# Norm statistics of a two-layer fp32 transformer step: squares added tile to tile on GpSimd before TensorE sums them over the partitions

## The diff under test

The squares go to four buffers in place of two. GpSimd adds squares of a group of tiles into the buffer of the group's first tile, and TensorE sums a group with one pair of matmuls. The second norm has two groups, tiles 0 to 6 and tile 7. The first norm of a layer (and the last norm) has five: (0, 1), (2, 3), (4, 5), 6 and 7; at a layer's end TensorE sums group 0 after "back" job 3 and group 1 after job 5, and the rest after job 7. The staging of the masks at the start moves to another place of the same scratch tile.

```diff
--- before.py
+++ after.py
@@ -266,6 +266,26 @@
 def n_keys(b, i):
     lo, hi_ = key_range(b, i)
     return hi_ - lo + (P if i < LT else 0)
+
+
+SQUARE_GROUPS = [((0, 1), (2, 3), (4, 5), (6,), (7,)), ((0, 1, 2, 3, 4, 5, 6), (7,))]
+SQUARE_IN = [(0, 1, 2, 3, 0, 1, 2, 3), (0, 1, 2, 1, 2, 1, 2, 3)]
+SQUARE_ADDS = [[(g[0], kt) for g in groups for kt in g[1:]] for groups in SQUARE_GROUPS]
+
+
+def groups_before(k, n):
+
+    return sum(len(g) for g in SQUARE_GROUPS[:k]) + n
+
+
+def adds_before(k, n):
+
+    return sum(len(a) for a in SQUARE_ADDS[:k]) + n
+
+
+def adds_upto(k, kt):
+
+    return adds_before(k, len([a for a in SQUARE_ADDS[k] if a[1] <= kt]))
 
 
 class Counted:
@@ -403,11 +423,11 @@
         hb = view(scr, 640, KT, P)
         ab = view(scr, 1664, 2, 2, P)
         sgb = view(scr, 2176, 2, 2 * P)
-        nsq = view(scr, 0, 2, T)
+        squares = [view(scr, at, T) for at in (0, 640, 3840, 4480)]
         rs = view(scr, 1280, T)
         xn = view(scr, 1920, 2, T)
         lbraw = view(scr, 0, DEPTH, 2 * BW)
-        mraw = view(scr, 4096, 2 * LEVELS, HD)
+        mraw = view(scr, 1920, 2 * LEVELS, HD)
 
 
         ada_sums = [view(o[:, :, :].rearrange("p a t -> p (a t)"), 4 * P * n, 2, 2 * P) for n in range(2)]
@@ -473,7 +493,8 @@
         ada_full = counted("ada_full", N_ADA, HEAD_PAIRS)
         ada_out = counted("ada_out", N_ADA, HEAD_PAIRS)
         sq_ready = counted("sq_ready", 2 * KT)
-        sq_used = counted("sq_used", 2 * KT)
+        sq_used = counted("sq_used", sum(len(g) for g in SQUARE_GROUPS))
+        sq_added = counted("sq_added", sum(len(SQUARE_ADDS[k]) for k in range(2)))
         rs_ready = counted("rs_ready", 2)
         xn_ready = counted("xn_ready", 2 * KT)
         h_ready = counted("h_ready", 2 * KT)
@@ -651,13 +672,18 @@
                 pair = x_ // 2
                 return view(ring[:, pair % RING, :], (x_ % 2) * UNIT, KT, P)
 
-            def stats(l, k):
-
-                for kt in range(KT):
-                    pe.wait_ge(sq_ready.sem, sq_ready.at(l, k * KT + kt + 1))
+            def stats(l, k, groups=None):
+
+                all_ = SQUARE_GROUPS[k]
+                for n in groups if groups is not None else range(len(all_)):
+                    g = all_[n]
+                    if len(g) > 1:
+                        pe.wait_ge(sq_added.sem, sq_added.at(l, adds_upto(k, g[-1])))
+                    else:
+                        pe.wait_ge(sq_ready.sem, sq_ready.at(l, k * KT + g[0] + 1))
                     for b, lo, hi_ in ((4, 0, LAT), (5, LAT, T)):
-                        mm = pe.matmul(ps[:, b, 0:hi_ - lo], c("ones"), nsq[:, kt % 2, lo:hi_],
-                                       start=(kt == 0), stop=(kt == KT - 1))
+                        mm = pe.matmul(ps[:, b, 0:hi_ - lo], c("ones"), squares[SQUARE_IN[k][g[0]]][:, lo:hi_],
+                                       start=(n == 0), stop=(n == len(all_) - 1))
                     mm.then_inc(sq_used.sem, 1)
 
             def product(dst, w, src, n_k):
@@ -846,6 +872,8 @@
                         for q in range(N_ADA):
                             if summed_at(q) + 1 == NB * KT + j.arg:
                                 modulation(l, q)
+                    if j.kind == "back" and j.arg in (3, 5):
+                        stats(l + 1, 0, (j.arg // 2 - 1,))
 
             def modulation(l, q):
 
@@ -1089,7 +1117,7 @@
                     run_job(l, START["moe"] + k, j, NBLK - 1)
                 arrived_pairs |= seen
                 run_part(l, "back")
-                stats(l + 1, 0)
+                stats(l + 1, 0, (2, 3, 4))
 
 
         @block.scalar
@@ -1115,10 +1143,12 @@
                         act.wait_ge(*out_of(l, job_at("out", "out", kt)))
                     else:
                         act.wait_ge(*out_of(l, kt - KT))
-                    if kt >= 2:
-                        act.wait_ge(sq_used.sem, sq_used.at(l, k * KT + kt - 1))
-                    act.activation(nsq[:, kt % 2, :], x[:, kt, :], ACT.Square).then_inc(sq_ready.sem, 1)
-                act.wait_ge(sq_used.sem, sq_used.at(l, (k + 1) * KT))
+                    if k == 0 and kt >= 4:
+                        act.wait_ge(sq_used.sem, sq_used.at(l, groups_before(k, kt // 2 - 1)))
+                    if k == 1 and 3 <= kt < 7:
+                        act.wait_ge(sq_added.sem, sq_added.at(l, adds_upto(k, kt - 2)))
+                    act.activation(squares[SQUARE_IN[k][kt]], x[:, kt, :], ACT.Square).then_inc(sq_ready.sem, 1)
+                act.wait_ge(sq_used.sem, sq_used.at(l, groups_before(k + 1, 0)))
                 act.activation(rs, banks(4, 2)[:, 0:T], ACT.Ln, bias=eps[:, 0:1], scale=1.0 / D).then_inc(*own.step())
                 act.wait_ge(*own.last)
                 act.activation(rs, rs, ACT.Exp, scale=-0.5).then_inc(*own.tell(rs_ready, rs_ready.at(l, k + 1)))
@@ -1924,6 +1954,16 @@
             def at_place(i):
                 return bass.IndirectOffsetOnAxis(ap=place_row[:, i:i + 1], axis=0)
 
+            def add_squares(l, k):
+
+                for n, (first_, kt) in enumerate(SQUARE_ADDS[k]):
+                    pool.wait_ge(sq_ready.sem, sq_ready.at(l, k * KT + kt + 1))
+                    if n > 0:
+                        pool.wait_ge(sq_added.sem, sq_added.at(l, adds_before(k, n)))
+                    alone(pool)
+                    acc = squares[SQUARE_IN[k][first_]]
+                    pool.tensor_tensor(acc, acc, squares[SQUARE_IN[k][kt]], ALU.add).then_inc(sq_added.sem, 1)
+
             def moe(l):
                 all_rows = A["slot_rows"].rearrange("b p d -> (b p) d")
                 pool.wait_ge(cleared, 16 * (NBLK + 1))
@@ -1968,6 +2008,7 @@
                                             in_=A["slot_y"].rearrange("b p d -> (b p) d"), in_offset=at_place(i))\
                         .then_inc(y_loaded.sem, 16)
 
+            add_squares(0, 0)
             pool.wait_ge(h_ready.sem, KT)
             for b in range(NBLK):
                 pool.dma_start(A["slot_rows"][b], A["zeros"]).then_inc(cleared, 16)
@@ -2002,7 +2043,9 @@
                     p_ = sbs[w % 3][:, :, 0:n]
                     pool.tensor_tensor(p_, p_, rinv[:, w % 3, :].unsqueeze(2).to_broadcast([P, 2, n]),
                                        ALU.mult).then_inc(att_p.sem, 1)
+                add_squares(l, 1)
                 moe(l)
+                add_squares(l + 1, 0)
 
 
 def constants():
```

## What the kernel has to compute

```python
def pre_mix(x, cond, lw):
    sh1, sc1, g1, sh2, sc2, g2 = adaln(cond, lw['w_ada'], lw['b_ada'])
    h = rmsnorm(x, lw['norm1_g']) * (1 + sc1) + sh1
    return split_cols(h @ lw['w_in']), (g1, sh2, sc2, g2)
...
def post_mix(x, branches, gates, mods, lw):
    g1, sh2, sc2, g2 = mods
    x = x + g1 * merge_branches(branches, gates, lw['w_branch'], lw['w_out'])
    h = rmsnorm(x, lw['norm2_g']) * (1 + sc2) + sh2
    return x + g2 * hier_moe(h, lw['router_g_w'], lw['router_g_b'], lw['router_e_w'], lw['router_e_b'],
                             lw['moe_w_gate'], lw['moe_w_up'], lw['moe_w_down'])
...
y_prompt = rmsnorm(xp, final_g)
...
y_sample = rmsnorm(xs, final_g)
```

## The kernel as it stood

| | |
|---|---|
| time, median of 3 runs | 2601.32 us (2600.71 to 2601.56) |
| profiled execution | 2601.23 us, span 2599.6 us |
| busy: TensorE (PE) | 2449.6 us, 94% of the span |
| busy: VectorE (DVE), ScalarE (ACT), GpSimd (POOL) | 1078.5, 408.0, 265.5 us |
| chain that ended last | PE 92%, DVE 3%, issue 2%, ACT 2%, DMA 1% |
| of the chain, the norm sums (PE, L659) | 2% |
| mean granted clock of TensorE | 0.967 |

### Profiler output for the unedited kernel

How to read it: one execution, slowest core, us unless ns; L and a number is a source line. 1 busy time by engine, 2 the same in 40 slices (tenths; PEclk the granted TensorE clock), 3 DMA queues, 4 the chain that set the end, 5 groups by cost and what they waited for, 6 DMA issues and landing times.

```text
span 2599.6 us, 36028 instructions
## 1 busy us (share of the span) xinstructions
PE 2449.6 (94%) x14028; PEld 1737.6 (67%) x14028; DVE 1078.5 (41%) x2233; ACT 408.0 (16%) x700; POOL 265.5 (10%) x415
## 2 busy tenths in 40 slices
PE   6999998999999889999789999899999998999994
PEld 5857775555555678888676666655555557888883
DVE  5657544655553121111165765545655512111112
ACT  2232242000000210000023223300000012000002
POOL 0045231000000010000002532200000001000000
PEclk8999998999999899999999999999999997999997
DMA  7310100333323058888721010023333312888882
GB/s 317 114 33 34 60 23 25 123 144 116 127 106 114 33 200 316 308 312 309 276 107 49 34 43 24 33 97 122 122 114 140 111 65 80 306 310 310 309 308 106
DMA packets 59174, 382.26 MB, mean 147 GB/s; under 512 B 7152, under 2 KB 9632, under 8 KB 18336
## 3 DMA queue, kind: packets, MB, share of 16 engines
q1 hardware_dynamic: 47376, 338.19, 37.1%
q0 software_dynamic: 7872, 30.48, 3.3%
q10 hardware_dynamic: 3792, 11.78, 1.2%
HBM read 363.10 MB, written 21.53 MB: 148 GB/s over the span
## 4 chain that ended last, share of the span: by engine, by line
PE 92%; DVE 3%; issue 2%; ACT 2%; DMA 1%; POOL 0%; DVEq 0%; ACTq 0%; POOLq 0%
PE ps L667 35%; PE ps L821 18%; PE ps L828 9%; PE ps L685 4%; PE ps L713 3%; PE ps L773 3%; PE ps L942 3%; PE ps L659 2%; PE ps L1013 2%; PE ps L856 1%; PE ps L766 1%; PE ps L690 1%; PE ps L1059 1%; PE ps L1027 1%; PE ps L879 1%
## 5 line engine op out<-in xcount | busy, mean ns | idle before, releaser
L667 PE MATMUL ps<-h_sb,ring_sb 128*128 128x512 f32 (+1 forms) x2304 | 639.6, 436 | 0.0
L667 PEld LDWEIGHTS ps<-h_sb,ring_sb 128*128 128x128 f32 x2304 | 354.3, 192 | 276.4 <-issue 276.3
L821 PEld LDWEIGHTS ps<-scr_sb,ring_sb 128*128 128x128 f32 x4096 | 467.3, 192 | 33.4 <-issue 33.4
L821 PE MATMUL ps<-scr_sb,ring_sb 128*128 128x128 f32 x4096 | 467.9, 275 | 3.4 <-ACT scr_sb L1166 3.4
L1507 DVE SCALAR_TENSOR_TENSOR o_sb<-ring_sb,cond_sb,o_sb 128x256 f32<-128x256 f32 x672 | 296.0, 482 | 11.9
L828 PE MATMUL ps<-ring_sb,scr_sb 128*128 128x512 f32 x512 | 231.9, 596 | 1.2 <-DVE scr_sb L1421 1.2
L1433 DVE SCALAR_TENSOR_TENSOR fm_sb<-ps,cs_sb,fm_sb 128x1024 f32 (+1 forms) x48 | 61.6, 1284 | 288.5 <-PE ps L828 288.5
L828 PEld LDWEIGHTS ps<-ring_sb,scr_sb 128*128 128x128 f32 x512 | 92.4, 190 | 95.5 <-issue 93.9
L1160 ACT ACTIVATE scr_sb<-ps 128x640 f32<-128x640 f32 x64 | 45.0, 703 | 684.3 <-PE ps L667 684.3
L667 PE MATMUL ps<-tmr_sb,ring_sb 128*128 128x512 f32 (+1 forms) x512 | 139.5, 435 | 2.2 <-DVE tmr_sb L1412 2.2
L1410 DVE TENSOR_TENSOR scr_sb<-ps,scr_sb 128x640 f32<-128x640 f32 x48 | 39.6, 825 | 225.3 <-PE ps L667 225.3
(11 more groups left out here) (260 smaller groups left out, 2635.4 us busy)
## 6 DMA issues: line engine op xcount, KB each, us to landing
ring_sb<-ws SPq DMA_DIRECT2D x312, 1024.0 KB, 4.9
slot_y<-fm_sb POOLq DMA_DIRECT2D x16, 512.0 KB, 5.8
tmr_sb<-slot_rows POOLq DMA_DIRECT2D x14, 512.0 KB, 4.5
lpa_sb<-lpa ACTq DMA_DIRECT2D x2, 2562.0 KB, 9.1
slot_rows<-zeros POOLq DMA_DIRECT2D x8, 512.0 KB, 8.5
tmr_sb<-wb SPq DMA_DIRECT2D x8, 512.0 KB, 5.7
scr_sb<-wb SPq DMA_DIRECT2D x8, 512.0 KB, 5.9
x_sb<-xT ACTq DMA_DIRECT2D x1, 2560.0 KB, 19.6
```

The lines of the kernel that those rows point to most:

```text
L667: mm = pe.matmul(dst[:, lo:hi_], w(k), src(k, lo, hi_), start=(k == 0), stop=(k == n_k - 1))
L821: mm = pe.matmul(dst[:, ft * P:(ft + 1) * P], w[:, k, :], hb[:, k, :], start=(k == 0), stop=(k == KT - 1))
```

## Measured

Change in run time: -0.59%.

The changed kernel took 2585.94 us (median of 4 runs, 2585.01 to 2587.41) beside 2601.44 us for the kernel before: ratio 0.9941, 95% interval 0.9926 to 0.9957, so 15.3 us less (11.2 to 19.2). Timed once more beside other kernels it took 2589.09 us (5 runs, 2584.53 to 2591.58): ratio 0.9954, interval 0.9940 to 0.9967, 12.0 us less (8.6 to 15.6). Each ratio is an estimate with its interval, and "us less" is worked out from it; it is not the quotient of the two medians, which lie 15.5 us apart in the first timing and 10.9 us in the second (2600.0 us before). The profiled execution took 2586.65 us, its span is 2585.0 us.

What follows compares the result with a forecast made beforehand. It took TensorE and its hand-over with ScalarE to bound the kernel where the change acts; 10.9 + 2.2 + 3 = 16 us less gave 2585.5 us, range 2580 to 2592, with 0.92 for faster.

Steps and rivals of the forecast that it cites:

- 10.9 us from the second norms: Second norm of each layer: Ln at 876.1 instead of 881.56 at layer 0, 5.4 us less, twice: 10.9 us.
- 2.2 us from the norms at the two layers' ends: Layers' ends: five groups remain, two between transposes, the first waiting for GpSimd; sums end 1.1 us earlier, twice: 2.2 us.
- 3 us from the norm at the start: First norm of the kernel: four squares ready by 27 us, sums end at about 40 instead of 43.2: 3 us.
- squares 2 to 7 wait: Second norm before the change: with only two square buffers, squares 2 to 7 wait for TensorE's 8.84 us of sums.
- GpSimd's additions are hidden in the second norm: Second norm: additions of about 1.5 us each hide behind the products, as a residual comes every 8.65 us.
- The strongest way to no gain: Layer ends and start: additions at two or three times 1.5 us stall TensorE, clock falls, some 12 us lost: 2597 us.

## Review

### Why the time was right and two of its three terms were not

The prediction said 16 us less, as a sum of three terms: 10.9 us from the second norms (one in each layer, behind the out products), 2.2 us from the norms at the two layers' ends (behind the transposes of the experts' result), 3 us from the norm at the start. The first was right; the other two were too large. The following spans are read from the profiles (us). Ln is ScalarE's step right behind the sums, h is the norm's result, and "input products" are those behind the first eight steps that wait for h one by one. "Second alone" has the change in the second norms only, "first alone" in the norms at the start and at the layers' ends only; "buffers" is the changed kernel with four buffers but no additions in the second norms.

| stretch | before | changed | changed, again | second alone | first alone | buffers |
|---|---|---|---|---|---|---|
| start to layer 0's input products | 79.03 | 76.57 | 78.47 | 78.98 | 78.19 | 76.77 |
| last out product to Ln, layer 0 | 8.88 | 3.41 | 3.42 | 3.42 | 8.89 | 8.85 |
| first transpose to layer 1's input products | 36.09 | 36.21 | 36.02 | 36.60 | 37.99 | 35.44 |
| last out product to Ln, layer 1 | 8.88 | 3.42 | 3.42 | 3.42 | 8.89 | 8.85 |
| first transpose to Ln, last norm | 17.32 | 16.00 | 16.01 | 17.31 | 16.00 | 17.47 |
| the rest of the span | 2449.40 | 2449.39 | 2450.56 | 2450.07 | 2448.54 | 2448.52 |
| span | 2599.6 | 2585.0 | 2587.9 | 2589.8 | 2598.5 | 2595.9 |

**The main cause: fewer sums on TensorE behind the last out product.** Before, TensorE summed eight squared tiles there for 8.84 us without a gap, and Ln waited for the last. Now seven tiles have been added up by GpSimd while the products ran, and only residual (1.01 us), square 7 (0.74 us) and one pair of sums are left. Ln starts 3.4 us behind the products in place of 8.9: 5.5 us, twice, 10.9 us. With the change in the second norms alone the kernel took 2591.03 us, 9.9 us less (6.5 to 13.0), and its profile has the same 3.42 us in both layers.

**It is the sums, not the buffers.** The prediction noted that squares 2 to 7 wait because there are only two buffers. True, but not a limit: with four buffers and no additions there, ScalarE was done 3.59 us before Ln, TensorE still summed for 8.82 us, and Ln came 8.85 us behind the products.

**GpSimd's additions are hidden in the second norm, as forecast.** The prediction took 1.5 us for one, from the range of GpSimd's attention products; it took 1.54 us. With each done twice, Ln there stayed at 3.42 us. The GPSIMD Engine Reference of the Trainium skill, section 3.1, gives 4497 ns for such an addition at 2048 elements; scaled to 640 elements that is an estimate of 1.41 us. The trace's 1.54 us is 0.13 us above it; no run here shows why.

**The gain isn't proportional to the pairs removed.** Six pairs of 1.1 us are 6.6 us, 5.5 were won: the end is now set by residual and square, and TensorE idles 0.79 us. With four groups in the second norm in place of two (tiles 0 to 4, 5, 6 and 7) Ln went from 3.41 to 4.53 us behind the products, 0.56 us for each pair more.

**The step that failed first: 2.2 us at the layers' ends.** There five groups of sums remain, the first (tiles 0 and 1, group 0) and the second of them between the transposes, and the prediction had TensorE wait for GpSimd ahead of the first and still end 1.1 us earlier, twice. The waits were there (1.46 us ahead of group 0, 1.67 us ahead of group 2), and Ln came 0.8 us earlier behind the first transpose at layer 0's end and 1.3 us at layer 1's: together 2.1 us, nearly the 2.2. The 1.3 us reached the end of the kernel. The 0.8 us did not, because at layer 0's end Ln is not the end of the stretch. In the changed kernel ScalarE put out a DMA just as VectorE handed it the first tile:

```profile
1313.51 1.49 ACTq L1333 DMA_DIRECT2D st_sb<-st_in  x1
1313.60 1.56 DVE L1412 TENSOR_TENSOR scr_sb<-x_sb,scr_sb 128x640 f32<-128x640 f32 x2 [2.38 <-ACT scr_sb L1154]
1315.19 8.83 ACT L1162 ACTIVATE h_sb<-scr_sb,mod_sb,amul_sb 128x512 f32<-128x512 f32 x16 [1.62 <-DVE scr_sb L1412]
```

and in the kernel before:

```profile
1321.98 0.67 ACTq L1303 DMA_DIRECT2D st_sb<-st_in  x1
1322.07 1.56 DVE L1382 TENSOR_TENSOR scr_sb<-x_sb,scr_sb 128x640 f32<-128x640 f32 x2 [5.86 <-ACT scr_sb L1124]
1322.99 8.83 ACT L1132 ACTIVATE h_sb<-scr_sb,mod_sb,amul_sb 128x512 f32<-128x512 f32 x16 [0.95 <-DVE scr_sb L1382]
```

The issue of that DMA took 1.49 us (1.29 us in the repeat) in place of 0.67, and the first product on the new h came 4.43 us (4.24 us) behind Ln, not 3.77. In all eight profiles of this case the issue took 1.29 to 1.49 us in the three where Ln came at 16.01 us and 0.67 us in the five where it came later; whether it is longer because Ln is earlier stays open. Over the whole stretch to layer 1's input products the table shows 36.09 before and 36.21 and 36.02 after: nothing won.

**What the clock adds at the layers' ends.** Ahead of the transposes TensorE waits 17 us for a DMA, and the granted clock is 0.50 to 0.65 in their first 4.5 us. In the kernel before, all sums came when it was 1.00 again; the change puts group 0 into the time in which TensorE is coming back from half its clock. With the additions as in the change, group 0 took 1.35 us in seven layer ends and 2.50 us, at 0.50, in three. Where it was fast, Ln came 16.0 us behind the first transpose; where it was slow, 17.5 to 17.7 us; with the sums as before the change 16.8 to 17.3 us. With a slow group Ln thus comes later than before the change. The Trainium skill's page "TensorE: Matmul & The Clock Gate", section "What's actually happening", says that the number of matmuls run at the low rate varies from run to run of the same kernel. These traces agree: over the same 64 matmuls at the start the changed kernel's two profiles have a granted clock of 0.72 and 0.58 (below), and with the first norms alone group 0 took 2.50 us at one layer end and 1.35 us at the other.

The time of the products on h behind Ln varies even more. With the first norms alone the stretch was 37.99 us, 1.9 us longer than before: 0.9 us of it lie ahead of Ln, 1.1 us in the first eight steps on h, which took 16.60 us at a granted clock of 0.84 (the window below) in place of 15.50 at 0.90:

```profile
1324.60:1341.00 16.40, 16.37 (x64) 14.04 (x65) 8.84 (x7) 7.60 (x14) 0.00 (x0) 0.84 0.33 136
```

In the kernel with four buffers and no additions in the second norms group 0 was slow as well, but these steps ran at 1.00 and took 14.08 us, and the stretch was 35.44 us, shorter than in any other profile. So the slow group alone doesn't decide the stretch; the clock over the products behind it moves it by more (14.08 to 16.60 us) than the 1.1 us that the prediction booked for it.

**The second step that failed: 3 us at the start.** The prediction had the sums end at about 40 us in place of 43.2. They did end earlier than 43.15, but at 42.36 in one profile of the changed kernel and at 40.99 in the other: the last three groups start only at 37.2 to 37.5 us, behind an addition. And behind them come 64 two-column matmuls for the modulation, whose time hangs on the clock. In the kernel before and in the repeat of the changed kernel these windows cover them:

```profile
43.00:54.40 11.40, 11.40 (x74) 11.40 (x73) 6.94 (x18) 1.53 (x2) 0.00 (x0) 0.68 0.80 318
```

```profile
41.60:53.70 12.10, 12.10 (x67) 12.10 (x66) 8.32 (x22) 0.96 (x2) 0.00 (x0) 0.58 0.88 345
```

The granted clock was 0.68 there before and 0.58 in the repeat, and the 64 matmuls took 12.14 us where they took 10.75: of 2.2 us won in the sums, 1.4 were given back. In the changed kernel's other profile, where the sums ended at 42.36, the 64 matmuls took 9.83 us at 0.72. So 0.6 to 2.5 us were won at the start, not 3. Why the clock differs there between two profiles of one kernel stays open.

**The sum.** With the change in the first norms alone (start and layers' ends) the kernel took 2600.17 us, 0.3 us less than before (2.6 less to 2.1 more), where the prediction had 5. The whole change won 15.3 us (11.2 to 19.2) when first timed and 12.0 us (8.6 to 15.6) when timed again. 10.9 us of this is the second norms'; the rest can't be told from the differences between executions. That the first timing met the forecast of 2585.5 us within 0.5 us was in part luck: two terms were too large, and its four runs (2585.01 to 2587.41 us) lie in the lower half of what the same kernel took later (2584.53 to 2591.58). The second timing, 2589.09 us, is 3.6 us above the forecast, inside the range of 2580 to 2592, and its medians lie 10.9 us apart.

The granted clocks of the timed runs fit this. Their mean granted clock has a median of 0.967 in the changed kernel's first timing and 0.965 in its second, 0.965 with the first norms alone, and 0.966 with the second norms alone; the kernel before has 0.966 to 0.967. In the second timing the fastest run (2584.53 us) had 0.967, the slowest (2591.58 us) 0.965. At which place of the kernel the timed runs lost it, they don't show.

**The strongest way to no gain** was named rightly and priced too low: the prediction gave 12 us back, to 2597 us, if the additions took two or three times 1.5 us and the granted clock fell in the gaps. With each addition done twice the kernel took 2605.85 us, 17 to 20 us more than the changed kernel and more than the kernel before. The waits of 3.1 and 3.3 us for GpSimd at layer 0's end were followed by groups at a granted clock of 0.50 and 0.67; each layer end was 6.1 to 6.2 us longer, of which the longer waits are about 3, and the first product on h at the start came 5.0 us later. Additions at their real speed cost less but don't stay clear of this: group 0 ran at 0.50 in three of ten layer ends.

**Open:** how often the slow group occurs in executions without a profile, and whether the groups placed after the last transpose would win at the layers' ends; neither was tried.

### What to carry to other kernels

Where one engine reduces tile by tile behind the last product, count what must follow the last tile and move all else ahead of it, onto an engine that is idle then; the gain ends where the last tile's own chain begins to set the time, here at 3.4 us. Do this where the tiles come slowly (one in 8.65 us here, against 1.54 us for an addition). Where they come every microsecond, the same additions become a wait of the busy engine. And don't book a microsecond won right behind a long wait of TensorE: what follows may run at half clock, and then gives it back: here the forecast had 5 us from the norms at the start and at the layers' ends, and the change there alone won 0.3 us (2.6 less to 2.1 more).

### What the runs showed of the hardware

- A GpSimd addition of two 128x640 float32 tiles took 1.53 to 1.59 us in the changed kernel, also beside VectorE's residuals at the layers' ends, and those took 340 to 752 ns, as in the kernel before (340 to 753). No contention showed.
- TensorE's pair of sums (512 and 128 columns, four records) took 1.35 us at a granted clock of 1.00 and 2.50 us at 0.50, both at the same place of the program; back to back at 1.00 it took 1.1 us.
- At the start the rows and the durations differ: the granted clock is given as 1.00 from 31 to 37 us, but single 512-column matmuls took up to 1201 ns there (1219 ns in the changed kernel), where they took at most 604 ns in the second norm. The last three groups there took 5.13 us in one profile of the changed kernel and 3.51 us in the other, both at a granted clock given as 1.00. Which of the two is wrong, or why, stays open.
- An issue of the same DMA from ScalarE's queue took 0.67 us in five profiles and 1.29 to 1.49 us in three, and then delayed ScalarE's next activation: it started 1.43 to 1.62 us after its last one in place of 0.95 or less.
- The 64 two-column matmuls at the start kept TensorE busy without a gap, and the granted clock over them was still only 0.57 to 0.74.
